# Every second low half of u in the first expert stage on GpSimd instead of VectorE

**Profiler page.** The page is one execution under the profiler, slowest core; times in us unless marked ns, Lnnn a source line. Parts: engine busy times, 40 slices in busy tenths (PEclk is TensorE's granted clock), DMA queues, the critical chain, the costliest instruction groups (busy, mean ns, idle before and its releaser), DMA issues.

```text
span 3984.4 us, 60373 instructions
## 1 busy us (share of the span) xinstructions
PE 3415.2 (86%) x23179; PEld 2613.5 (66%) x23179; DVE 2435.9 (61%) x4890; ACT 1206.3 (30%) x2124; POOL 1559.1 (39%) x1308
## 2 busy tenths in 40 slices
PE   5989977887986666777999999999979999989997
PEld 3888836777665664455677777777756666666665
DVE  4743342230787776775587887878747676664345
ACT  3422212232431112213223523535532222222222
POOL 0221100023236662453454554454525555554530
PEclk8999985888998996788999999999989999999998
DMA  5211151324247564757999999999999999999992
GB/s 210 69 60 50 47 219 53 130 78 139 74 120 256 175 193 152 266 197 279 322 342 331 358 356 323 377 326 373 333 344 379 393 395 376 384 391 387 387 346 80
DMA packets 383630, 1002.92 MB, mean 252 GB/s; under 512 B 37129, under 2 KB 135377, under 8 KB 375664
## 3 DMA queue, kind: packets, MB, share of 16 engines
q0 software_dynamic: 150912, 549.52, 37.6%
q1 hardware_dynamic: 232432, 449.49, 31.8%
HBM read 892.33 MB, written 106.55 MB: 251 GB/s over the span
## 4 chain that ended last, share of the span: by engine, by line
PE 36%; DMA 8%; DVE 5%; ACT 2%; issue 1%; SPq 1%; POOL 0%; DVEq 0%; ACTq 0%
PE hid_ps L3377 19%; PE kept_ps L3707 7%; DMA v_raw<-in_v 6%; PE ff_ps L2582 5%; PE score_ps L3707 3%; PE gates_ps L3387 2%; DVE u_rows L2525 1%; ACT first L3421 1%; DVE dl L3774 1%; DVE first L3449 1%; DMA hidden_back<-hidden_saved 1%; DMA qt<-query_saved 1%; DMA v_rows<-in_v,idx_v 1%; DVE w_low L3780 0%; DVE acc L3787 0%
## 5 line engine op out<-in xcount | busy, mean ns | idle before, releaser
L2487 POOL DMA_INDIRECT u_rows<-in_u_rows,idx_u x512 | 657.8, 1285 | 852.3 <-DVE dots L2525 773.5
L2498 POOL DMA_INDIRECT v_rows<-in_v,idx_v x512 | 567.4, 1108 | 416.4 <-PE ff_ps L2582 204.1
L2525 DVE CUSTOM_DVE_ANT_0 u_rows<-u_rows,x_rows 128x1024 f32<-128x1024 f32 x384 | 475.9, 1252 | 29.9 <-DVE acc L3787 10.2
L3377 PE MATMUL hid_ps<-dh,u_high 128*128 128x512 f32 x1152 | 464.2, 403 | 5.2 <-DVE u_low L3460 5.2
L3377 PE MATMUL hid_ps<-dl,u_high 128*128 128x512 f32 x1152 | 462.8, 402 | 0.0
L3377 PE MATMUL hid_ps<-dh,u_low 128*128 128x512 f32 x1152 | 461.5, 401 | 0.0
L3652 ACT ACTIVATE dh<-v_raw 128x1024 fp32r<-128x1024 f32 x128 | 135.8, 1061 | 597.1 <-DMA v_raw<-in_v 384.4
L3707 PE MATMUL kept_ps<-w_high,dh 128*128 128x512 f32 x768 | 313.9, 409 | 0.0
L3707 PE MATMUL kept_ps<-w_high,dl 128*128 128x512 f32 x768 | 306.7, 399 | 0.0
L3707 PE MATMUL kept_ps<-w_low,dh 128*128 128x512 f32 x768 | 305.1, 397 | 0.0
L3460 DVE TENSOR_TENSOR u_low<-u_raw,u_high 128x1024 fp32r<-128x1024 f32 x144 | 176.4, 1225 | 160.0 <-ACT u_high L3402 154.8
(11 more groups left out here) (611 smaller groups left out, 7507.4 us busy)
## 6 DMA issues: line engine op xcount, KB each, us to landing
u_raw<-in_u SPq DMA_DIRECT2D x128, 512.0 KB, 6.6
v_raw<-in_v SPq DMA_DIRECT2D x128, 512.0 KB, 8.4
hidden_saved<-hid SPq DMA_DIRECT2D x128, 256.0 KB, 6.2
gates_saved<-gates SPq DMA_DIRECT2D x32, 1024.0 KB, 7.3
hidden_back<-hidden_saved SPq DMA_DIRECT2D x128, 256.0 KB, 10.3
g_back<-gates_saved SPq DMA_DIRECT2D x64, 320.0 KB, 12.0
slab_late<-in_w_ada SPq DMA_DIRECT2D x16, 1024.0 KB, 7.4
g_back<-gates_saved SPq DMA_DIRECT2D x32, 384.0 KB, 16.3
```

Source lines behind the costliest of these rows:

```text
L2487: self.nc.gpsimd.indirect_dma_start(self.u[:, n % RU], None, self.io["u_rows"], bass.IndirectOffsetOnAxis(ap=index, axis=axis)).then_inc(l ...
L2498: self.nc.gpsimd.indirect_dma_start(self.v[:, n % RV], None, self.io["v"], bass.IndirectOffsetOnAxis(ap=index, axis=0)).then_inc(self.v_la ...
L2525: V.tensor_tensor_reduce(self.u[:, n % RU], self.u[:, n % RU], self.rows(i), 1.0, 0.0, ALU.mult, ALU.add, accum_out=self.dots[:, i % 2, k: ...
L3377: mm = nc.tensor.matmul(ps[b % 2][:], u[:, b % RING, k], h[:, k], start=at == 0, stop=at == 3 * KD - 1)
```

**Starting point.**

- Median of 3 runs: 3999.0 us
- Profiled execution, span: 3984.4 us
- First expert stage, from its first to its last matmul on u: 1819.5 to 2958.8 us
- PE busy in the span: 3415.2 us (86%)
- DVE busy in the span: 2435.9 us (61%)
- POOL busy in the span: 1559.1 us (39%)

**Task.**

```python
q = (xb @ peer_wq)...            # queries
s1, s2 = q[:, :, 0] @ keys[0].T, q[:, :, 1] @ keys[1].T
...                              # top 16 of the sums: idx, gate (softmax)
u = peer_u[idx]
act = gelu(einsum('bkd,bd->bk', u, xb))
out = einsum('bk,bkd->bd', gate * act, peer_v[idx])
```

**Modification.** The low halves of odd blocks are formed by GpSimd, at the same place in the list, and counted on a semaphore of their own; the load of a raw buffer and TensorE wait on the semaphore of the block's parity. In the plan, VectorE's clock is no longer charged for odd blocks.

```diff
@@ plan_up
-                low += LOW
+                low += LOW * (1 - b % 2)
@@ peer_up
+        u_low = (u_low_even, u_low_odd)
@@ sync
-                            sp.wait_ge(u_low, b - 1)
+                            sp.wait_ge(u_low[b % 2], b // 2)
@@ gpsimd
                 for e in order:
-                    select.on_pool(pool, e)
+                    if e[0] == "low_u" and e[1] % 2:
+                        b = e[1]
+                        pool.wait_ge(u_high, b + 1)
+                        if b >= RING:
+                            pool.wait_ge(summed, b - RING + 1)
+                        nc.gpsimd.tensor_tensor(ul[:, b % RING], raw[:, b % 2], uh[:, b % RING].bitcast(F32), ALU.subtract)\
+                            .then_inc(u_low_odd, 1)
+                    else:
+                        select.on_pool(pool, e)
@@ tensor
                         if q == 0:
-                            pe.wait_ge(u_low, b + 1)
+                            pe.wait_ge(u_low[b % 2], b // 2 + 1)
@@ vector
-                    elif e[0] == "low_u":
+                    elif e[0] == "low_u" and e[1] % 2 == 0:
...
-                            .then_inc(u_low, 1)
+                            .then_inc(u_low_even, 1)
```

More of the change, by code:

```diff
@@ L3297, in peer_up @@
         flat_ps = select.flat_ps
-        (u_high, u_low, summed, finished, h0, h1, first_even, first_ready, second_ready, g_summed, g_taken, g0_stored, g1_stored) = sems(
-            ph, "u_high_ready", "u_low_ready", "hid_summed", "hid_finished", "hid0_stored", "hid1_stored",
+        (u_high, u_low_even, u_low_odd, summed, finished, h0, h1, first_even, first_ready, second_ready, g_summed, g_taken, g0_stored, g1_stored) = sems(
+            ph, "u_high_ready", "u_low_even_ready", "u_low_odd_ready", "hid_summed", "hid_finished", "hid0_stored", "hid1_stored",
             "first_even", "first_ready", "second_ready", "gates_summed", "gates_taken", "gates0_stored", "gates1_stored")
```

**Predicted.** The prediction took TensorE to bound the stage, with only 50 us of idle time to win. Its terms summed as 3999 - 14 + 5 + 4 = 3994 us, 8 times in 10 between 3962 and 4036 us.

**Outcome.** The kernel now needs 0.62% more time.

| | before | after |
|---|---|---|
| Median | 3996.3 us (10 runs) | 4021.1 us (10 runs) |
| Ratio | | 1.0062, 95% interval 1.0045 to 1.0079 |
| Profiled execution, span | 3984.4 us | 4022.7 us |
| First expert stage, first to last matmul on u | 1139.7 us | 1164.7 us |
| From the stage's end to the program's end | 1025.2 us | 1026.2 us |

The kernel became about 25 us slower, and the stage that the change touches is 25.0 us longer. Nothing ahead of the stage differs between the two kernels, and still the stage began at 1819.5 us in one profiled execution and at 1831.8 us in the other; over all profiled kernels of this study it began between 1817.1 and 1839.7 us.

The account below looks back on a forecast made before the run.

Parts of the forecast that it names:

- What bounds the stage: First expert stage: TensorE, busy for 1090.2 of 1140 us, bounds it, so only its 50 us of idle time can be won.
- The gain of 14 us at the gate tables: TensorE's waits for gate tables: a less held-up VectorE delivers them sooner, winning a quarter of 55.6 us, some 14 us.
- The 5 us for GpSimd's queue: Subtractions queued behind GpSimd's gathers free odd raw buffers up to 3.9 us later; mostly hidden, charged at 5 us.
- The strongest way to slower: Later raw-buffer release delays loads and ScalarE's rounding; a sixth reaches TensorE at 72 odd blocks: 47 us, for 4046 us.
- The 4 us for fewer pieces between gate tables: Plan charged less for VectorE: fewer matmul pieces between gate tables, some tables back to back with TensorE idle; 4 us lost.

**Why the prediction was wrong.**

The main cause of the measured loss is the planner's line (`low += LOW * (1 - b % 2)`, the halved charge), not the engine that subtracts. With the halved charge alone, VectorE still forming all low halves, the kernel measured 1.0072 of the time before (1.0050 to 1.0093) and its first expert stage was 21.8 us longer; with the subtractions on GpSimd but the plan of before, 1.0007 (0.9993 to 1.0021) and 0.8 us shorter. The change itself measured 1.0062, its stage 25.0 us longer.

Two terms of the sum failed: a gain of 14 us that did not come, and a cost of 4 us for the plan that was 21.8 us. The gate phases below are the four stretches of the stage in which TensorE sums gate tables, 32 in each.

- **What bounds the stage: right.** TensorE was held to bound it, with only 50 us to win. It ran the same 5665 matmuls before and after, and the time it lost is idle time (+17.3 us) and slower matmuls (+7.7 us).
- **The gain of 14 us at the gate tables: it did not come.** The prediction took it that VectorE, 88 us lighter, would deliver the tables sooner. VectorE hardly became lighter: its busy time in the stage went from 859.2 to 853.9 us, because 75.6 us came back as longer operations of VectorE that overlap a subtraction on GpSimd. The prediction has no term for this. With only the subtractions moved, TensorE's waits at the gate tables' matmuls were 47.4 us, and 42.6 before. The prediction also left out the longest of these waits, for ScalarE to empty the buffer that a table is summed in: 23.8 us before, 39.7 after the change.
- **The 5 us for GpSimd's queue: if anything too high.** TensorE waited 8.0 us for low halves where it had waited 5.2, and with only the subtractions moved the stage was no longer than before. The strongest way to slower, later release of the raw buffers (47 us), is not what happened: the loss is there without GpSimd, and with only the subtractions moved ScalarE waited 23.5 us for loads of u, in place of 43.3.
- **The 4 us for fewer pieces between gate tables: this is the step that failed by most.** The mechanism was named, and its cost mis-sized: the planner's line by itself cost 21.8 us in the stage, over five times as much. The prediction priced only tables that come back to back; TensorE's idle time in the gate phases grew by 7.7 us with the line alone. Another 5.7 us were idle time elsewhere, and 8.3 us were longer matmuls; the sum had no term for either. Among the idle time are 3.3 us of longer waits for loads of queries. The halved charge lets the plan's VectorE finish its tables and selections sooner, so 56 pieces in place of 67 stand in the gate phases. Each piece is 8 matmuls of 0.234 us, so 11 x 1.9 = 21 us of work went out of those phases; but a table goes through VectorE, ScalarE and TensorE, and after the change two sums with nothing between them started 1.9 us apart at the median, though a sum takes 1.05 us. The phases lasted 328.3 us before, 319.7 us with the line alone and 331.0 us after the change: at most 9 of the 21 us came back. The pieces were then worked off behind the last table, where TensorE is never idle. The 11 pieces stand in the two plans and could have been counted ahead of the forecast. With the charge halved only where a gate table comes next the kernel measured 1.0049, halved everywhere else 1.0028, and taken away everywhere 1.0127.
- **What the sum left out.** Behind idle time of TensorE the granted clock fell to its lower level, as in the fourth gate phase after the change, at 0.50 for 6.8 us behind 2.59 us of idle time. The gate phases' clock, 1.00, 1.00, 0.98 and 1.00 before, was 0.92, 0.98, 1.00 and 0.96 after. Weighted by their lengths this is an estimated 1.6 us lost before and 11.9 us after; 7.0 us of the latter lie in the first phase, in which TensorE also waited 3.9 us for a load of queries.

Open is how the 21.8 us divide between the gate tables and the rest of the plan: the intervals of the two halves of the edit, 1.0029 to 1.0069 and 1.0012 to 1.0045, overlap. Nor is it shown that GpSimd costs more in a packed plan. With the full charge kept at the tables and GpSimd subtracting, the kernel measured 1.0052 (1.0030 to 1.0075), its stage 17.7 us longer; with the same order of work and all of these subtractions on VectorE, 1.0028 and 10.0 us longer. These intervals overlap too, and 5.3 of the 7.7 us between the two executions are TensorE's waits for loads of queries (12.4 and 7.1 us). In the plan of the change itself GpSimd cost nothing that the runs resolve: 1.0062 with it, 1.0072 without. Why TensorE waits longer for query loads in one plan than in another was not tried.

**What to carry to other kernels.**

Where a planner lays out several engines in one list, an edit of its cost table reorders the work of all engines, and is an experiment of its own: time it apart from the change that it goes with. What matters there is which engine has work left to fill the time in which a chain of engines hands a result on; work taken out of a phase whose length the chain sets is mostly paid for a second time elsewhere, as here 12 or more of 21 us. And what is taken off VectorE and given to GpSimd counts as a gain only after the trace shows VectorE's busy time to have fallen.

**What the runs showed of the hardware that was not expected.**

VectorE and GpSimd did not run two-input operations side by side. Timeline after the change, a subtraction on GpSimd and a dot product on VectorE (start us, duration us):

```profile
2093.69 2.42 POOL L3369 TENSOR_TENSOR u_low<-u_raw,u_high 128x1024 fp32r<-128x1024 f32 x1
...
2093.86 3.34 DVE L2525 CUSTOM_DVE_ANT_0 u_rows<-u_rows,x_rows 128x1024 f32<-128x1024 f32 x1
```

The dot, 1.22 us as a rule, began 0.17 us behind the subtraction and ended 1.09 us after it: it waited for all of it. All 21 dots that began during a subtraction ended 1.08 to 1.09 us behind it, and with only the subtractions moved 28 of 30 were stretched. Of the 78.8 us by which VectorE's operations in the stage exceed their usual (median) durations, 75.6 us lie in operations that overlap a subtraction. The other way about, a subtraction that began while VectorE was in such an operation took up to 3.73 us where 2.41 us is usual. The searches for maxima (57 of FIND_INDEX8, 21 of MAX8 and 35 of MATCH_REPLACE8) and the one reduction caught in a subtraction kept their durations. Operations with one input were not all spared: a CAST (L3223) took 2.51 us where 0.43 us is usual, a TENSOR_SCALAR (L3226) 2.42 us where 0.22 us is.

The Trainium skill, page "SBUF — State Buffer", section "Who interferes with whom", states this as a rule: the port pair that the two engines share is an exclusive lock, and a VectorE instruction with two inputs in SBUF contends with a GpSimd instruction that reads SBUF. The trace agrees, with 21 of 21 dots stretched. Of the 88 us taken off VectorE, 75.6 us came back in this way.
